# A transformer block on eight cores: where the first FFN's weights are cast and stored, and when the last FFN's are cast

## The chip, the cores and the metric

The kernel runs on all 8 cores of one Trainium2 chip. Each core works on its own share and none waits for another. The metric is the device time in microseconds of the slowest core. All times are of one launch.

## The reference, cut to what matters

One block: a first FFN, a mixer of latent attention and a state-space part, cross attention with a memory, and a second FFN. All inputs and weights are float32. What the change touches are the two FFNs:

```
x = x + 0.5 * swiglu(rms_norm(x, ffn1_norm), ffn1_w_gate, ffn1_w_up, ffn1_w_down)
...
x = x + 0.5 * swiglu(rms_norm(x, ffn2_norm), ffn2_w_gate, ffn2_w_up, ffn2_w_down)

swiglu(h, w_gate, w_up, w_down) = (silu(h @ w_gate) * (h @ w_up)) @ w_down
```

The model width is 1024, the FFN's inner width 2752. All matmuls take bf16 operands, so each weight has to be turned from float32 into bf16 once per core.

## The kernel before, in words

Each core handles one sequence of 4096 tokens in the first FFN, in 8 passes (p, 0 to 7) of 512 tokens. This is stage A (a_pe, a_act, a_dve, a_sp, a_pool: one function for each engine). Stage C is attention and state-space mixer, stage D the cross attention and the second FFN, in 4 passes (8 to 11) over the core's own 2048 tokens.

A pass reads all of the FFN's weights. It has 22 "gu" steps (f, 0 to 21): 8 matmuls for gate (L347) and 8 for up (L353), the last step gate only. Then 8 "down" steps (d, 0 to 7) of 22 matmuls each (L366). The weights come as tiles: `wgu` holds 6 gu tiles (NS = 6) and `wd` holds 3 down tiles. A tile's slot is free for the next tile when the matmuls that read it are done. Between the FFN's steps the engines do the projections of the pass before ("sides": kr, ckv, cq, u, kn, v, q), and in passes 2 to 5 tables for the mixer on DVE and ACT.

The order on every engine is written out in order_a: a list of steps that each engine's function walks through, taking those that it has work in. A DMA is issued by SP (a_sp, with its own loops over p, f and d) or by GpSimd (a_pool). Both block: an engine that waits for a semaphore ahead of a DMA issues nothing behind it. Only the transfers issued by GpSimd turn float32 into bf16 on the way (queue q0 in the profile); SP's run on q1.

What happens to the weights before the change:

- Pass 0: GpSimd loads each tile from the float32 weights with a cast (cast_wgu, L1168, and cast_wd, L1174), all 22 gu and 8 down tiles ahead of everything else it has to do. SP waits for each to land and stores the bf16 tile to a copy in DRAM, `wguB` (L1108) or `wdB` (L1126). A slot may be filled again once its matmuls are done and its store has landed.
- Passes 1 to 7: SP loads the tiles from the bf16 copy (load_wgu, L411, and load_wd, L422).
- GpSimd then loads `w_in`, `w_ukv` and `w_uq` (L1186 to L1188), and walks order_a for its stores of intermediate results (x1D, uD, KnD, krD, VD, QnD, QrD) and for the "cast2" steps: 30 pieces of the second FFN's weights, cast from DRAM to DRAM (L1216, L1218), six in each of passes 1 to 5.

Of the kernel before, what the change touches and what calls it, by code (L numbers as in the profile page):

```python
# [17 lines left out]
NF = 22  # L18
WGU = 21 * 2048 + 1024
NS = 6  # L20
# [123 lines left out]
    return out  # L144


def order_a():
    out = [("sq1", 0, k) for k in range(8)] + [("n1sum", 0), ("h", 0)]
    piece = 0
    for c in range(8):  # L150
        gu, dn, late = {}, {}, {}
        if c:
            gu, dn, _ = post_sides(c - 1)
        else:
            gu = FIRST_SIDE
        if c >= 2:
            late = post_sides(c - 2)[2]
        tables = table_sides(c - 2) if 2 <= c < 6 else {}
        for f in range(NF):
            out.append(("gu", c, f))  # L160
            out += late.get(f, []) + gu.get(f, []) + tables.get(f, [])
            if c < 7 and f >= 14:
                out.append(("sq1", c + 1, f - 14))
            if c and f % 5 == 4 and piece < 30:
                out.append(("cast2", c, f, piece))
                piece += 1
        if c < 7:
            out += [("n1sum", c + 1), ("h", c + 1)]
        for d in range(8):
            out.append(("down", c, d))  # L170
            out += dn.get(d, [])
            if c and d in (1, 5) and piece < 30:
                out.append(("cast2", c, NF - 1, piece))
                piece += 1
    gu, dn, late = post_sides(7)
    was = post_sides(6)[2]
    for f in range(NF):
        out += was.get(f, []) + gu.get(f, [])
    for d in range(8):
# [64 lines left out]
def emit(nc, known, stack):  # L244
# [71 lines left out]
    F = {}  # L316
# [80 lines left out]
    def gu_cols(f):  # L397
        return f * 2048, 2048 if f < NF - 1 else 1024

    def load_wgu(e, w, sc, i):  # L400

        p, f = 8 * sc + i // NF, i % NF
        s = i % NS
        c0, n = gu_cols(f)
        if i >= NS:
            w.wait_ge(*w.at("up", 8 * sc + (i - NS) // NF, (i - NS) % NF))
            if sc == 0 and i - NS < NF:
                w.wait_ge(*w.at("wgu_st", i - NS))
        if sc == 0:
            w.wait_ge(*w.at("wgu_st", f))  # L410
        e.dma_start(out=F["wgu"][:, s, 0:n], in_=wguB[sc][:, c0:c0 + n]).then_inc(*dma["wgu_in%d" % s].up("wgu", p, f))  # L411

    def load_wd(e, w, sc, i):
        p, d = 8 * sc + i // 8, i % 8
        s = i % 3
        if i >= 3:
            w.wait_ge(*w.at("down", 8 * sc + (i - 3) // 8, (i - 3) % 8))
            if sc == 0 and i - 3 < 8:
                w.wait_ge(*w.at("wd_st", i - 3))
        if sc == 0:  # L420
# [677 lines left out]
    def a_sp(e, w):  # L1098
# [3 lines left out]
        for p in range(8):  # L1102
            for f in range(NF):
                i = p * NF + f
                if p == 0:
                    c0, n = gu_cols(f)
                    w.wait_ge(*w.at("wgu", 0, f))
                    e.dma_start(out=wguB[0][:, c0:c0 + n], in_=F["wgu"][:, f % NS, 0:n]).then_inc(*dma["wgu_out%d" % (f % NS)].up("wgu_st", f))  # L1108
                if i + NS >= NF and i + NS < 8 * NF:
                    load_wgu(e, w, 0, i + NS)  # L1110
                if f == 5 and p < 7:
                    if p:
                        w.wait_ge(*w.at("st_own", p - 1))
                        w.wait_ge(*w.at("hb2", p - 1, 7))
                    e.dma_start(out=F["xs"][(p + 1) % 2][:, :, :], in_=xTv[:, p + 1, :, :]).then_inc(*dma["x_in%d" % ((p + 1) % 2)].up("x", p + 1))
                if f == 1 and p:
                    load_pos(e, w, p - 1)
                if f == 6 and 2 <= p < 6:
                    load_tables(e, w, p - 2)
                if f == NF - 1 and 2 <= p < 6:  # L1120
                    store_tables(e, w, p - 2)
            for d in range(8):
                i = p * 8 + d
                if p == 0:
                    w.wait_ge(*w.at("wd", 0, d))
                    e.dma_start(out=wdB[0][:, d, :].rearrange("p (f c) -> p f c", c=128), in_=F["wd"][:, d % 3, :, :]  # L1126
                                ).then_inc(*dma["wd_out%d" % (d % 3)].up("wd_st", d))
                if i + 3 >= 8 and i + 3 < 64:
                    load_wd(e, w, 0, i + 3)
        load_pos(e, w, 7)  # L1130

# [28 lines left out]
        e.dma_start(out=posi[:, :], in_=pos_d[:, c * 512:(c + 1) * 512]).then_inc(*dma["pos_in"].up("pos", c))  # L1160

    def a_pool(e, w):
        def cast_wgu(f):
            c0, n = gu_cols(f)
            if f >= NS:
                w.wait_ge(*w.at("up", 0, f - NS))
                w.wait_ge(*w.at("wgu_st", f - NS))
            e.dma_start(out=F["wgu"][:, f % NS, 0:n], in_=wgu_d[0][:, c0:c0 + n]).then_inc(*dma["wgu_cast%d" % (f % NS)].up("wgu", 0, f))  # L1168

        def cast_wd(d):  # L1170
            if d >= 3:
                w.wait_ge(*w.at("down", 0, d - 3))
                w.wait_ge(*w.at("wd_st", d - 3))
            e.dma_start(out=F["wd"][:, d % 3, :, :], in_=wd_d[0][:, d, :].rearrange("p (f c) -> p f c", c=128)  # L1174
                        ).then_inc(*dma["wd_cast%d" % (d % 3)].up("wd", 0, d))
        for f in range(NF):
            cast_wgu(f)
            if f == 1:
                e.dma_start(out=wkv[:, :, :], in_=W["w_xkv"].rearrange("p (k f) -> p k f", k=8)).then_inc(*dma["wkv_in"].up("wkv"))
            if f >= NF - 3:  # L1180
                cast_wd(f - (NF - 3))
        for d in range(3, 8):
            cast_wd(d)
        for k in ends_m:
            w.wait_ge(*w.at(*k))
        e.dma_start(out=w_in[:, :, :], in_=W["w_in"].rearrange("p (k f) -> p k f", k=8)).then_inc(*dma["win_in"].up("w_in"))  # L1186
        e.dma_start(out=w_ukv[:, :, :], in_=W["w_ukv"].rearrange("p (k f) -> p k f", k=2)).then_inc(*dma["wukv_in"].up("w_ukv"))
        e.dma_start(out=w_uq[:, :, :], in_=W["w_uq"].rearrange("p (k f) -> p k f", k=3)).then_inc(*dma["wuq_in"].up("w_uq"))  # L1188
        for it in order_a():
            kind = it[0]  # L1190
            c = it[1] if len(it) > 1 else None
            if kind == "st_own":
                w.wait_ge(*w.at("res", c, 7))
                e.dma_start(out=x1D[:, :, c * 256:(c + 1) * 256], in_=F["xs"][c % 2][:, :, 0:256]).then_inc(*dma["own_out"].up(*it))
            elif kind == "st_u":
# [931 lines left out]
```

## Time and profile before

| What | us |
|---|---|
| median of 3 runs | 2742.78 (2734.0 to 2864.98) |
| the profiled execution | 2740.41 |
| its span on the slowest core (core 7) | 2738.9 |
| spans of the 8 cores | 2716.4 to 2738.9 |
| PE busy | 2223.0 (81%) |
| DVE, ACT, GpSimd busy | 1076.7, 894.0, 202.0 |

The rows shown below are of core 7, in microseconds from the start of its span. The profile's own time is within 2.4 us of the median, so terms read from it may be set against either. "MB" is a million bytes; for a casting DMA it counts the bf16 side, which is half of what is read.

### The profile page before, as it was taken

To read this page: it belongs to the slowest core of one execution; us is meant where nothing else is said; L and a number is where in the kernel's file an instruction comes from. 1 tells how busy PE (TensorE), PEld (TensorE's weight loads), DVE (VectorE), ACT (ScalarE), POOL (GpSimd) and SP (SyncE) were. 2 spreads that over 40 slices of the span, in tenths; PEclk is the share of its full clock that TensorE was granted. 3 is DMA by queue.
4 is the path that set the end of the run, shared out by engine and by line. 5 is a ranking of instruction groups with operands and counts; after the bars stand their busy time and mean duration, and the time that the engine had idled before them with its cause. 6 is when DMAs were issued, how large, how long until landed. Compare 5 with 4: busy or idle time off the path is not lost.

```text
span 2738.9 us, 30162 instructions; the slowest of 8 cores (2716.4 to 2738.9 us)
## 1 busy us (share of the span) xinstructions
PE 2223.0 (81%) x10004; PEld 914.6 (33%) x10004; DVE 1076.7 (39%) x2198; ACT 894.0 (33%) x1490; POOL 202.0 (7%) x296
## 2 busy tenths in 40 slices
PE   5767998797897987999995377888355998999997
PEld 2323433343342332444432122222021443444443
DVE  2112245546446355424234265543143344343421
ACT  2312343332332423334234243443333233332310
POOL 1100000000000000000000353320000000000000
PEclk9978999999999998999996679898677999999999
DMA  9989655464564655545321833321532335363352
GB/s 205 217 199 227 159 160 160 124 192 111 149 188 104 175 155 141 164 147 154 102 92 39 262 84 72 84 61 17 94 123 77 96 110 175 107 189 97 108 166 84
DMA packets 158919, 367.68 MB, mean 134 GB/s; under 512 B 62896, under 2 KB 78896, under 8 KB 156464
## 3 DMA queue, kind: packets, MB, share of 16 engines
q1 hardware_dynamic: 137520, 282.12, 35.3%
q0 software_dynamic: 21248, 83.64, 14.5%
q8 instruction: 83, 1.36, 0.2%
q14 instruction: 68, 0.56, 0.1%
HBM read 343.03 MB, written 84.53 MB: 156 GB/s over the span
## 4 chain that ended last, share of the span: by engine, by line
PE 49%; DVE 16%; DMA 13%; ACT 8%; SPq 6%; issue 6%; POOL 1%; DVEq 0%; ACTq 0%; POOLq 0%
PE ps L366 12%; PE ps L347 10%; PE ps L353 8%; SPq L1304 3%; DMA wguB<-wgu 3%; DMA wgu<-i_ffn_wgu 3%; PE ps L1752 2%; DMA wdB<-wd 2%; PE ps L1419 2%; PE ps L1395 2%; DVE hs L920 1%; DVE act L389 1%; DMA mixc<-i_mixc 1%; SPq L1329 1%; ACT sil L377 1%
## 5 line engine op out<-in xcount | busy, mean ns | idle before, releaser
L347 PE MATMUL ps<-hbf,wgu 128*128 128x512 bf16 x1408 | 360.6, 402 | 109.6 <-DVE act L389 80.1
L366 PE MATMUL ps<-act,wd 128*128 128x512 bf16 (+1 forms) x1408 | 330.2, 387 | 24.1 <-DMA wd<-i_ffn_wd 24.1
L353 PE MATMUL ps<-hbf,wgu 128*128 128x512 bf16 x1344 | 326.3, 387 | 0.0
L389 DVE TENSOR_TENSOR act<-ps,sil 128x512 bf16<-128x512 f32 (+1 forms) x176 | 121.5, 690 | 412.0 <-PE ps L353 227.1
L347 PEld LDWEIGHTS ps<-hbf,wgu 128*128 128x128 bf16 x1408 | 139.6, 102 | 300.5 <-issue 175.7
L1511 ACT ACTIVATE PT<-ps 128x1024 bf16<-128x1024 f32 (+3 forms) x160 | 142.9, 894 | 265.0 <-PE ps L1398 264.8
L366 PEld LDWEIGHTS ps<-act,wd 128*128 128x128 bf16 (+1 forms) x1408 | 138.1, 99 | 215.1 <-issue 70.6
L353 PEld LDWEIGHTS ps<-hbf,wgu 128*128 128x128 bf16 x1344 | 134.4, 100 | 168.8 <-issue 24.7
L347 PE MATMUL ps<-hbf_d,wgu_d 128*128 128x512 bf16 x704 | 172.1, 389 | 14.8 <-DVE hbf_d L1919 14.8
L377 ACT ACTIVATE sil<-ps 128x512 f32<-128x512 f32 (+1 forms) x176 | 104.2, 592 | 187.5 <-PE ps L347 182.8
L366 PE MATMUL ps<-act_d,wd_d 128*128 128x512 bf16 x704 | 160.1, 380 | 0.0
L353 PE MATMUL ps<-hbf_d,wgu_d 128*128 128x512 bf16 x672 | 159.5, 380 | 0.0
L389 DVE TENSOR_TENSOR act_d<-ps,sil_d 128x512 bf16<-128x512 f32 x88 | 60.8, 697 | 205.8 <-PE ps L353 160.8
L673 ACT ACTIVATE hs<-xs 128x512 bf16<-128x512 f32 x64 | 40.3, 629 | 297.8 <-DVE xs L394 297.8
L1395 PE MATMUL ps<-Qa,Ka 128*128 128x512 bf16 (+3 forms) x320 | 96.5, 387 | 49.0 <-DMA Va<-VD 27.2
L1419 PE MATMUL ps<-PT,Va 128*128 128x512 bf16 (+3 forms) x320 | 94.7, 380 | 45.6 <-DVE PT L1567 20.2
L394 DVE SCALAR_TENSOR_TENSOR xs<-ps,xs 128x512 f32<-128x512 f32 x64 | 44.2, 691 | 184.1 <-PE ps L366 183.7
L347 PEld LDWEIGHTS ps<-hbf_d,wgu_d 128*128 128x128 bf16 x704 | 70.3, 100 | 103.3 <-issue 26.4
L366 PEld LDWEIGHTS ps<-act_d,wd_d 128*128 128x128 bf16 x704 | 67.6, 98 | 93.3 <-issue 17.6
L353 PEld LDWEIGHTS ps<-hbf_d,wgu_d 128*128 128x128 bf16 x672 | 66.0, 98 | 80.3 <-issue 2.3
L1837 ACT ACTIVATE hs_d<-xs_d 128x512 bf16<-128x512 f32 x64 | 40.3, 630 | 160.5 <-DVE xs_d L1907 160.5
L1752 PE MATMUL ps<-ycat,w_o 128*128 128x512 bf16 x256 | 67.3, 416 | 26.9 <-DVE ycat L1896 26.9
(307 smaller groups left out, 2654.1 us busy)
## 6 DMA issues: line engine op xcount, KB each, us to landing
wgu<-wguB SPq DMA_DIRECT2D x147, 512.0 KB, 4.2
wgu_d<-wguB SPq DMA_DIRECT2D x84, 512.0 KB, 3.6
wd<-wdB SPq DMA_DIRECT2D x56, 704.0 KB, 4.7
wd_d<-wdB SPq DMA_DIRECT2D x32, 704.0 KB, 4.2
xs<-i_xT SPq DMA_DIRECT2D x8, 2048.0 KB, 12.3
wgu<-i_ffn_wgu POOLq DMA_DIRECT2D x21, 512.0 KB, 18.3
wguB<-wgu SPq DMA_DIRECT2D x21, 512.0 KB, 16.6
wguB<-i_ffn_wgu POOLq DMA_DIRECT2D x21, 512.0 KB, 7.3
```

What stands on the lines that cost most here:

```text
L347: i = e.matmul(pg, lhsT=wt[:, k, 0:128], rhs=F["hbf"][:, k, :], start=k == 0, stop=k == 7)
L353: i = e.matmul(pu, lhsT=wt[:, k, 128:256], rhs=F["hbf"][:, k, :], start=k == 0, stop=k == 7)
L366: i = e.matmul(P[d % 4], lhsT=F["wd"][0:fs, s, f, :], rhs=F["act"][0:fs, f, :], start=f == 0, stop=f == NF - 1)
L377: e.activation(out=F["sil"][0:fs, f % 2, :], in_=P[2 * f % 4][0:fs, :], func=AF.Silu).then_inc(*ACs.up("sil", p, f))
L389: e.tensor_tensor(out=F["act"][0:fs, f, :], in0=up, in1=F["sil"][0:fs, f % 2, :], op=ALU.mult).then_inc(*DVs.up("act", p, f))
L394: e.scalar_tensor_tensor(out=x[:, d, :], in0=P[d % 4], scalar=0.5, in1=x[:, d, :], op0=ALU.mult, op1=ALU.add).then_inc(*DVs.up("res", p, d))
L673: e.activation(out=hs[:, d, :], in_=F["xs"][c % 2][:, d, :], func=AF.Square).then_inc(*ACs.up("sqx", c, d))
L1304: e.dma_start(out=yD[c, :, :, m, t, k, :].rearrange("g h j -> h g j"), in_=yev[16 * k:16 * k + 16, :, t, 32 * m:32 * m + 32]).then_inc(*dm ...
L1395: e.matmul(P[b + z][:, c0:512], lhsT=Ka[:, kb // 4, 2 * hp + z, ks], rhs=Qa[:, m % 2, 2 * hp + z, c0:512], start=True, stop=False)
L1419: e.matmul(P[4 + z][:, c0:512], lhsT=Va[:, kb, h * 128:(h + 1) * 128], rhs=PT[:, s, z, c0:512], start=i == 0, stop=i == ln - 1)
L1511: e.activation(out=PT[:, n % 4, :, c0:512], in_=PS[:, b:b + 2, c0:512], func=AF.Exp, scale=SCALE).then_inc(*ACs.up("exp", n))
L1752: i = e.matmul(b, lhsT=w_o[:, k, d * 128:(d + 1) * 128], rhs=ycat[:, k, :], start=k == 0, stop=k == 7)
```

## The change

It has four parts.

1. Passes 0 and 1, and the odd tiles of pass 2, load their gu and down tiles from the float32 weights with a cast (from_f32), issued by GpSimd. The other tiles are loaded by SP from the bf16 copy as before.
2. The bf16 copy is stored in pass 1 (even tiles) and pass 2 (odd tiles) instead of in pass 0 (stored_in). Nothing is stored in pass 0.
3. GpSimd no longer issues all casts of pass 0 first. It walks order_a from the start and issues a tile's load at the step whose matmuls free its slot. `wkv` comes behind six gu tiles instead of two, the first three down tiles at step f = 8, and `w_in`, `w_ukv`, `w_uq` at step f = 19 of pass 0, ahead of down tiles 3 to 7.
4. The cast2 pieces lie in passes 3 to 7 instead of 1 to 5, again six a pass.

```diff
+def from_f32(p, i):
+
+    return p < 2 or p == 2 and i % 2 == 1
+
+
+def stored_in(i):
+
+    return 1 + i % 2
...
-            if c and f % 5 == 4 and piece < 30:
+            if c >= 3 and f % 5 == 4 and piece < 30:
...
-            if c and d in (1, 5) and piece < 30:
+            if c >= 3 and d in (1, 5) and piece < 30:
...
         if i >= NS:
             w.wait_ge(*w.at("up", 8 * sc + (i - NS) // NF, (i - NS) % NF))
-            if sc == 0 and i - NS < NF:
-                w.wait_ge(*w.at("wgu_st", i - NS))
+            if sc == 0 and (i - NS) // NF == stored_in((i - NS) % NF):
+                w.wait_ge(*w.at("wgu_st", (i - NS) % NF))
+        if sc == 0 and from_f32(p, f):
+            e.dma_start(out=F["wgu"][:, s, 0:n], in_=wgu_d[0][:, c0:c0 + n]).then_inc(*dma["wgu_cast%d" % s].up("wgu", p, f))
+            return
...
-                if p == 0:
+                if p == stored_in(f):
                     c0, n = gu_cols(f)
-                    w.wait_ge(*w.at("wgu", 0, f))
-                    e.dma_start(out=wguB[0][:, c0:c0 + n], in_=F["wgu"][:, f % NS, 0:n]).then_inc(*dma["wgu_out%d" % (f % NS)].up("wgu_st", f))
-                if i + NS >= NF and i + NS < 8 * NF:
+                    w.wait_ge(*w.at("wgu", p, f))
+                    e.dma_start(out=wguB[0][:, c0:c0 + n], in_=F["wgu"][:, i % NS, 0:n]).then_inc(*dma["wgu_out%d" % (i % NS)].up("wgu_st", f))
+                if i + NS < 8 * NF and not from_f32((i + NS) // NF, (i + NS) % NF):
                     load_wgu(e, w, 0, i + NS)
...
+        for f in range(NS):
+            load_wgu(e, w, 0, f)
+        e.dma_start(out=wkv[:, :, :], in_=W["w_xkv"].rearrange("p (k f) -> p k f", k=8)).then_inc(*dma["wkv_in"].up("wkv"))
         for it in order_a():
             kind = it[0]
             c = it[1] if len(it) > 1 else None
-            if kind == "st_own":
+            if kind == "gu":
+                i = c * NF + it[2] + NS
+                if i < 8 * NF and from_f32(i // NF, i % NF):
+                    load_wgu(e, w, 0, i)
+                if c == 0 and it[2] == 8:
+                    for d in range(3):
+                        load_wd(e, w, 0, d)
+                if c == 0 and it[2] == 19:
+                    for k in ends_m:
+                        w.wait_ge(*w.at(*k))
+                    e.dma_start(out=w_in[:, :, :], in_=W["w_in"].rearrange("p (k f) -> p k f", k=8)).then_inc(*dma["win_in"].up("w_in"))
```

The down tiles are treated in the same way in load_wd, a_sp and a_pool.

GpSimd's issues before, from the program's first DMA to the first cast2 pieces of pass 1 (`wgu<-i_ffn1_wgu` is a cast of a gu tile, 128x2048 elements, `wd<-i_ffn1_wd` of a down tile, 128x2816):

```order
L1168 DMA wgu<-i_ffn1_wgu 128x2048 x2
L1179 DMA wkv<-i_w_xkv 128x8192
L1168 DMA wgu<-i_ffn1_wgu 128x2048 x18
L1174 DMA wd<-i_ffn1_wd 128x2816
L1168 DMA wgu<-i_ffn1_wgu 128x2048
L1174 DMA wd<-i_ffn1_wd 128x2816
L1168 DMA wgu<-i_ffn1_wgu 128x1024
L1174 DMA wd<-i_ffn1_wd 128x2816 x6
L1186 DMA w_in<-i_w_in 128x10240
L1187 DMA w_ukv<-i_w_ukv 128x2048
L1188 DMA w_uq<-i_w_uq 128x3072
L1194 DMA x1D<-xs0 1024x1x256
```

The same place with the change, pass 0 and the first steps of pass 1:

```order
L420 DMA wgu<-i_ffn1_wgu 128x2048 x6
L1182 DMA wkv<-i_w_xkv 128x8192
L420 DMA wgu<-i_ffn1_wgu 128x2048 x9
L434 DMA wd<-i_ffn1_wd 128x2816 x3
L420 DMA wgu<-i_ffn1_wgu 128x2048 x6
L420 DMA wgu<-i_ffn1_wgu 128x1024
L420 DMA wgu<-i_ffn1_wgu 128x2048 x4
L1196 DMA w_in<-i_w_in 128x10240
L1197 DMA w_ukv<-i_w_ukv 128x2048
L1198 DMA w_uq<-i_w_uq 128x3072
L420 DMA wgu<-i_ffn1_wgu 128x2048 x2
L434 DMA wd<-i_ffn1_wd 128x2816 x8
```

Six gu tiles of pass 1 (the four and the two around `w_in`) and, in the last row, three down tiles of pass 1 now stand in this queue; the other weights' loads have moved ahead of down tiles 3 to 7 of pass 0.

SP's issues before, from the first store of a gu tile to the last store of a down tile (`wguB1<-wgu` is a store, `wgu<-wguB1` a load of pass 1):

```order
L1108 DMA wguB1<-wgu 128x2048 x6
L1115 DMA xs1<-i_xT 128x4096
L1108 DMA wguB1<-wgu 128x2048 x11
L411 DMA wgu<-wguB1 128x2048
...
L1126 DMA wdB1<-wd 128x2816 x6
L422 DMA wd<-wdB1 128x2816
L1126 DMA wdB1<-wd 128x2816
L422 DMA wd<-wdB1 128x2816
L1126 DMA wdB1<-wd 128x2816
L422 DMA wd<-wdB1 128x2816
L411 DMA wgu<-wguB1 128x2048 x2
```

And with the change, where the same stretch of the queue lies in pass 1:

```order
L1132 DMA xs1<-i_xT 128x4096
L1125 DMA wguB1<-wgu 128x2048
L1177 DMA posi<-i_pos 128x512
L1125 DMA wguB1<-wgu 128x2048 x2
L1132 DMA xs0<-i_xT 128x4096
L1125 DMA wguB1<-wgu 128x2048 x6
L424 DMA wgu<-wguB1 128x2048
L1125 DMA wguB1<-wgu 128x2048
L424 DMA wgu<-wguB1 128x2048
L1125 DMA wguB1<-wgu 128x2048
L424 DMA wgu<-wguB1 128x2048
L1143 DMA wdB1<-wd 128x2816 x3
```

The 22 stores of gu tiles ahead of pass 1's first load have become 11 in pass 1, the load of the second input tile `xs1` has moved to the program's start, and no gu tile of pass 1 stands behind a store of a down tile any more.

## Rows read from the trace of the kernel before

**Rows 1.** Windows by pass: length, engines' busy time, granted clock, DMA share, GB/s.

```profile
core 7: us, PE busy (x) PEld busy (x) DVE busy (x) ACT busy (x) POOL busy (x), PEclk, DMA share, GB/s
0.00:221.00 221.00, 143.00 (x595) 59.59 (x595) 36.37 (x62) 54.89 (x86) 18.39 (x38) 0.88 0.96 206
221.00:388.00 167.00, 147.06 (x671) 65.47 (x671) 52.20 (x85) 51.02 (x91) 5.89 (x10) 0.94 0.69 178
388.00:570.00 182.00, 152.50 (x689) 66.46 (x688) 94.77 (x264) 62.98 (x125) 7.67 (x13) 0.96 0.54 151
...
1126.00:1260.00 134.00, 127.95 (x580) 56.87 (x579) 47.49 (x79) 46.98 (x84) 3.34 (x5) 0.97 0.51 151
1260.00:1430.00 170.00, 163.14 (x769) 74.08 (x767) 60.35 (x104) 58.03 (x109) 6.39 (x11) 0.99 0.38 113
```

**Rows 2.** Waits, 0 to 270 us: us in total, times, longest.

```profile
POOL wgu L1168 <- DMA wguB<-wgu: 89.1, 12, 33.1
POOL wd L1174 <- DMA wdB<-wd: 72.0, 5, 50.8
...
PE ps L366 <- DMA wd<-i_ffn_wd: 24.1, 2, 19.0
...
PE ps L347 <- DMA wgu<-i_ffn_wgu: 21.9, 12, 6.1
```

**Rows 3.** Timeline of PE, passes 0 and 1: start, us, instructions, idle before.

```profile
30.14 3.55 PE L347 MATMUL ps<-hbf,wgu 128*128 128x512 bf16 x8 [7.32 <-DVE hbf L913]
...
152.28 15.30 PE L366 MATMUL ps<-act,wd 128*128 128x512 bf16 x66
186.59 16.87 PE L366 MATMUL ps<-act,wd 128*128 128x512 bf16 x66 [19.01 <-DMA wd<-i_ffn_wd]
208.51 12.89 PE L366 MATMUL ps<-act,wd 128*128 128x512 bf16 x44 [5.05 <-DMA wd<-i_ffn_wd]
221.33 1.90 PE L347 MATMUL ps<-hbf,wgu 128*128 128x512 bf16 x8
...
266.54 3.57 PE L347 MATMUL ps<-hbf,wgu 128*128 128x512 bf16 x8 [15.70 <-DVE act L389]
```

**Rows 4.** Timeline of PE, pass 1 from its seventh gu step to pass 2.

```profile
269.90 3.17 PE L353 MATMUL ps<-hbf,wgu 128*128 128x512 bf16 x8
...
335.80 5.01 PE L366 MATMUL ps<-act,wd 128*128 128x512 bf16 x22
...
388.45 1.89 PE L347 MATMUL ps<-hbf,wgu 128*128 128x512 bf16 x8
```

**Rows 5.** Timeline of SP's issues around the start of pass 1.

```profile
234.89 0.32 SPq L422 DMA_DIRECT2D wd<-wdB  x1
...
250.98 0.32 SPq L422 DMA_DIRECT2D wd<-wdB  x1
251.39 2.23 SPq L411 DMA_DIRECT2D wgu<-wguB  x2
```

**Rows 6.** DMA of the first 222 us: queues (packets, MB, share), then issues (KB, us to landing).

```profile
q0 software_dynamic: 4538, 20.65, 62.1%
q1 hardware_dynamic: 5634, 24.94, 33.5%
...
wgu<-i_ffn_wgu POOLq DMA_DIRECT2D x21, 512.0 KB, 18.3
...
wd<-i_ffn_wd POOLq DMA_DIRECT2D x8, 704.0 KB, 16.0
...
w_in<-i_w_in POOLq DMA_DIRECT2D x1, 2560.0 KB, 33.7
```

**Rows 7.** DMA queues from 181 to 188 us, when only casts moved.

```profile
q0 software_dynamic: 188, 0.97, 97.8%
```

**Rows 8.** DMA queues from 14 to 40 us.

```profile
q0 software_dynamic: 462, 3.25, 79.1%
```

More of the change, by code:

```diff
@@ L417, in load_wd @@
             w.wait_ge(*w.at("down", 8 * sc + (i - 3) // 8, (i - 3) % 8))
-            if sc == 0 and i - 3 < 8:
-                w.wait_ge(*w.at("wd_st", i - 3))
+            if sc == 0 and (i - 3) // 8 == stored_in((i - 3) % 8):
+                w.wait_ge(*w.at("wd_st", (i - 3) % 8))
+        if sc == 0 and from_f32(p, d):
+            e.dma_start(out=F["wd"][:, s, :, :], in_=wd_d[0][:, d, :].rearrange("p (f c) -> p f c", c=128)
+                        ).then_inc(*dma["wd_cast%d" % s].up("wd", p, d))
+            return
         if sc == 0:
@@ L1123, in a_sp @@
                 i = p * 8 + d
[L1124 to L1128, printed above, removed]
+                if p == stored_in(d):
+                    w.wait_ge(*w.at("wd", p, d))
+                    e.dma_start(out=wdB[0][:, d, :].rearrange("p (f c) -> p f c", c=128), in_=F["wd"][:, i % 3, :, :]
+                                ).then_inc(*dma["wd_out%d" % (i % 3)].up("wd_st", d))
+                if i + 3 < 64 and not from_f32((i + 3) // 8, (i + 3) % 8):
                     load_wd(e, w, 0, i + 3)
@@ L1162, in a_pool @@
     def a_pool(e, w):
[L1163 to L1188, printed above, removed]
+        for f in range(NS):
+            load_wgu(e, w, 0, f)
+        e.dma_start(out=wkv[:, :, :], in_=W["w_xkv"].rearrange("p (k f) -> p k f", k=8)).then_inc(*dma["wkv_in"].up("wkv"))
         for it in order_a():
@@ L1191, in a_pool @@
             c = it[1] if len(it) > 1 else None
-            if kind == "st_own":
+            if kind == "gu":
[9 more added lines that the diff above has]
+                    e.dma_start(out=w_in[:, :, :], in_=W["w_in"].rearrange("p (k f) -> p k f", k=8)).then_inc(*dma["win_in"].up("w_in"))
+                    e.dma_start(out=w_ukv[:, :, :], in_=W["w_ukv"].rearrange("p (k f) -> p k f", k=2)).then_inc(*dma["wukv_in"].up("w_ukv"))
+                    e.dma_start(out=w_uq[:, :, :], in_=W["w_uq"].rearrange("p (k f) -> p k f", k=3)).then_inc(*dma["wuq_in"].up("w_uq"))
+            elif kind == "down":
+                i = c * 8 + it[2] + 3
+                if i < 64 and from_f32(i // 8, i % 8):
+                    load_wd(e, w, 0, i)
+            elif kind == "st_own":
                 w.wait_ge(*w.at("res", c, 7))
```

## The prediction

> **What bounds the kernel now.** I read the windows by pass first. In pass 0 (0 to 221 us) the DMA engines are busy 0.96 of the time and PE 143.0 of 221 us [rows 1]; in pass 1 the DMA share is 0.69 and in pass 2 0.54, while PE is busy 147 of 167 and 152.5 of 182 us [rows 1]. So pass 0 is bound by DMA, and the later ones are not. Pass 2 (3 to 5 are like it) takes longer than pass 1 because DVE and ACT make tables beside it: DVE is 94.8 us busy against 52.2.
>
> The waits then say what the DMA time goes into. GpSimd stands 89.1 us before casts of gu tiles and 72.0 us before casts of down tiles, each time for the store of the tile that was in the slot [rows 2]. PE loses 21.9 us in twelve short waits for gu tiles (one tile's cast behind another's store), and in the down steps it stands 19.01 and 5.05 us for down tiles [rows 2, 3]. Pass 1 starts at 221.33. Then its seventh gu step starts only at 266.54, after 15.70 us of idling [rows 3]: the profile names DVE, which was done, but SP's timeline shows the true cause. SP issued a down tile's load at 234.89 and the next at 250.98, each behind the store of the same tile, and only at 251.39 the gu loads of pass 1 that stand behind them [rows 5]. PE then restarts slowly: its first two groups of 8 matmuls take 3.57 and 3.17 us [rows 3, 4] where one takes 1.89 [rows 4], 3.0 us more. So the stores cost time in two places: they fill the DMA engines in pass 0, and they hold SP at the start of pass 1.
>
> **Prices.** In the first 222 us q0 carries only casts: 20.65 MB in 62.1% of 222 us = 137.9 us, so 6.68 us per MB (150 GB/s, counted on the bf16 side). q1 (stores, plain loads) moved 24.94 MB in 33.5% = 74.4 us, so 2.98 us per MB [rows 6]. The shares add up (to 0.956), so times of the two queues may be added. The sum 212 us leaves 10 us of the 222 in which nothing moved, mostly where SP stood. The cast's price has two bounds: 0.97 MB in 97.8% of 7 us, 7.1 us per MB [rows 7], and 3.25 MB in 79.1% of 26 us, 6.3 us per MB [rows 8]. I take 6.68, the one with the most bytes behind it. A gu tile is 512 KB = 0.524 MB and so 3.5 us of casting, a down tile 704 KB = 0.721 MB [rows 6] and 4.8 us. A down step's 22 matmuls take 5.01 us [rows 4], 0.22 each, so a gu step's 16 take 3.5: the casts of a pass keep up with PE, with hardly a margin. Sizes of the other transfers are elements of the tensor times its bytes, as w_in, 128 x 10240 x 2 = 2.62 MB, the 2560 KB of its row [rows 6].
>
> The Trainium skill (HBM Reference, Specifications) gives a core some 358 GB/s of HBM when both cores of a pair stream. Counted by what is read, a cast at 150 GB/s reads 300 GB/s, below that; by the page it would cost 5.6 us per MB. Rows 7, 8 and the whole of pass 0 lie on the slow side of it.
>
> **The change, part by part: pass 0.** Its end is set by the last down tile, which now lands behind everything that is in q0 ahead of it. In q0: 17.04 MB of tiles (21.5 gu, 8 down), wkv 2.10, w_in, w_ukv and w_uq 3.93 (they now stand ahead of down tiles 3 to 7, so all of them count), and six gu tiles of pass 1, 3.15. Together 26.2 MB x 6.68 = 175 us. The queue never runs empty: until step f = 14 four or five tiles are waiting in it, since PE frees a slot at least every 4 to 5 us, and wkv and the first down tiles (2.16 MB) put it behind. On q1: two input tiles 4.19, memory and constants 1.17, three stores of pass 1's even tiles 1.57, which SP can do as soon as they land; 6.9 MB x 2.98 = 21 us. With 4 us for the start and gaps (2 of them before the first byte) tile 7 lands at 200. PE then needs its 22 matmuls, 5 us, and about 2 us for the landing and a slow start: pass 1 starts at 207 instead of 221.3, a gain of 14 us. The bounds: at 7.1 us per MB the casts take 186 us and pass 1 starts at 218 (gain 3); at 6.3 it is 165 us and 197 (gain 24).
>
> PE will not be even: after down tile 2 it waits for w_in and the others (26 us of queue) and tile 3, one wait of some 30 us. It costs nothing beyond the sum.
>
> **Pass 1.** The stall at its seventh step goes: its tiles are cast by GpSimd, issued when pass 1's first steps free the slots, and SP has no store of pass 0 left. That gives 15.7 + 3.0 = 18.7 us, if the tiles come in time. What is late next is q0. From 200 us on it needs for the rest of pass 1: 15.5 gu tiles 8.13 MB, 8 down tiles 5.77, three gu tiles of pass 2 1.57: 15.5 MB x 6.68 = 103 us. Plain transfers: x1D and uD 1.57, stores of 8 even gu tiles 4.19 and 4 down tiles 2.88, the next input 2.10, positions 0.26, three bf16 loads 1.57: 12.6 MB x 2.98 = 38 us. Sum 141 us, ready at 341. PE's pass took 167.1 us (221.33 to 388.45 [rows 3, 4]), without the stall 148.4, so it ends at 355 and needs its last down tile at about 350. A margin of 9 us: DMA stays hidden, closely. At 7.1 us per MB the sum is 148 us from 211 on, still ahead of 218 + 148. Bounds for this part: the full 18.7, and below, the slower rival.
>
> GpSimd now has stores between its casts that wait: x1D (0.5 MB ahead of the next input), uD at step 13, KnD at down step 4, whose landing it waits for. Each stands at a step whose data PE has just made, and six gu slots (17 us) or two down steps (12 us) lie between a free slot and its next use, so I cost them at nothing. If that cover is gone, each costs its transfer, some 3 to 7 us. SP's input load waits for x1D behind up to three casts, which delays the stores of tiles 6 and 8 by about 15 us; tile 12 needs that slot, with PE still 10 us away from it.
>
> **Pass 2.** 8.4 MB of casts (56 us), 8.4 MB of stores and 8.7 MB of loads (51 us), some 8 MB of other transfers (24 us): 131 us of DMA in a pass of 182 us. Nothing is late; nothing is gained, since no weight was late before.
>
> **Cast2.** Twelve pieces leave passes 1 and 2, where they were no part of a wait of PE. They go to passes 6 and 7: 4 gu and 8 down pieces, 7.9 MB x 6.68 = 53 us over 304 us in which the DMA share is 0.38 to 0.51 [rows 1]. At nothing. GpSimd has no first-FFN weight to load there, and stage D, which reads the copy, comes after the whole of stage C.
>
> **The sum.** 14.3 + 18.7 = 33 us. 2740.4 - 33 = 2707; the median of the runs lies 2.4 us above the profiled execution, so 2709, between 2721 and 2700 with the two bounds of the cast's price.
>
> **The rivals.**
>
> A, casts go faster than now, since no stores disturb them. For it: rows 8, and the range of 6.3 to 7.1 by stretch. Against it: the one stretch with casts alone is the slowest [rows 7]. At 5.5 us per MB, as far below rows 8 as rows 8 lie below rows 7, the casts of pass 0 take 144 us, pass 1 starts at 144 + 25 + 7 = 176, and the time is 2743 - 45 - 19 = 2679. The HBM share of the Trainium skill (HBM Reference, Specifications) would put the casts at nearly this price.
>
> B, slower: the weights of pass 1 come late, because DMA-bound casting has moved from one pass to two. For it: a cast took 18.3 us from issue to landing for a gu tile and 16.0 us for a down tile in pass 0 [rows 6], and the cover is 17 and 12 us. The place is the down steps of pass 1 and the last ten gu steps, which have no sides. If pass 1 goes as pass 0 did, 30.14 to 221.33, it takes 191 us and ends at 398 instead of 388.5, and the odd tiles of pass 2 add up to 5: 2743 + 10 + 5 = 2758. It decides from the point where issue to landing of a down tile exceeds 12 us. Against it: those 16.0 us hold a queue filled by w_in and full stores; the DMA sum of pass 1 is 141 of 148 us.
>
> C, no gain: casts at 7.1 us per MB (gain 3 us) and half the cover in pass 1 gone, so that waits of 1 to 2 us at most steps take back the 18.7: about 2740.
>
> **How the numbers follow.** Chances: the forecast with its bounds (2695 to 2725) 0.60; A 0.13; B 0.15; C 0.12. The time is that of the likeliest, 2709. The range: down to A's 2680, up to 2745, which takes in C and leaves out most of B. About 2% (55 us) is what a measurement of this kernel can tell from no change. Faster by over 2% needs a time below 2688: A, with a little less than its chance and some of the forecast's edge, 0.13. Slower by over 2% (over 2797) is beyond B, 0.03. The rest, 0.84, is within 2%.
>
> **What would show it.** Right: no store in the first 120 us; q0 at 6.5 to 6.9 us per MB over pass 0; pass 0 with one wait of PE for a down tile of 25 to 35 us in its fourth down step; pass 1's first matmul at 203 to 212; no wait of over 3 us for `wgu` or `wd` in pass 1; pass 2 starting 30 to 36 us earlier than at 388.45; the same distances from there on. Wrong: a start of pass 1 before 195 (price of casts), waits for `wd` in pass 1's down steps adding up to over 10 us (B), or a later start of stage C than the shift of pass 2 explains.

## The result

The changed kernel takes 2700.31 us, median of 4 runs (2693.94 to 2704.75), against 2738.39 us for the kernel before in the same comparison: ratio 0.9869, 95% interval 0.9831 to 0.9907. A second comparison on another occasion gave 0.9862 (0.9832 to 0.9891). By the ratio that is 36 us, within 2%; forecast were 2709 us and 33 us. The profiled execution took 2699.81 us, span 2698.3 us on core 4. Runs disturbed by a lower granted clock on one die are left out of the ratios (of the eight in the second comparison only two are left), and so is the profile of that second comparison.

From the page of the profile after, the engines' busy times and the queues:

```profile
PE 2202.6 (82%) x9807; PEld 913.8 (34%) x10004; DVE 1078.2 (40%) x2198; ACT 894.2 (33%) x1490; POOL 225.5 (8%) x341
...
q1 hardware_dynamic: 131040, 256.69, 32.6%
q0 software_dynamic: 27728, 109.07, 20.5%
```

The queues show that the change does what it says: 25.4 MB moved from q1 to q0, casts in place of plain loads. DVE and ACT are busy as long as before. Of the 39.6 us that stage A became shorter (table below, mean of the cores), 27 are idle time of PE and 13 are busy time. That PE is busy for less fits the waits that are gone: behind a long wait its first group of 8 matmuls takes 3.57 us where 1.89 is usual.

Where it went is read from PE's timeline: each pass starts with the first gate group behind a down step. The table is worked out from PE's timelines, as means over the eight cores of the profiled execution (us):

| kernel | pass 1 starts | pass 1 | pass 2 starts | pass 2 | passes 3 to 5 | passes 6, 7 | end of stage A |
|---|---|---|---|---|---|---|---|
| before | 219.0 | 169.2 | 388.2 | 183.1 | 553.4 | 298.9 | 1423.5 |
| changed | 197.7 | 149.6 | 347.2 | 190.7 | 547.8 | 298.2 | 1383.9 |
| difference | -21.3 | -19.6 | -41.0 | +7.6 | -5.6 | -0.7 | -39.6 |

Four terms, one of them a loss. First, PE in passes 0 to 2 of core 4 after: start, length, instructions, idle before (the first three rows answer to [rows 3]; the first groups of passes 1 and 2 start at 196.86 and 344.92).

```profile
29.65 3.57 PE L357 MATMUL ps<-hbf,wgu 128*128 128x512 bf16 x8 [7.32 <-DVE hbf L930]
...
98.36 3.57 PE L357 MATMUL ps<-hbf,wgu 128*128 128x512 bf16 x8 [6.98 <-DMA wgu<-i_ffn_wgu]
...
169.47 27.46 PE L376 MATMUL ps<-act,wd 128*128 128x512 bf16 x108 [24.55 <-DMA wd<-i_ffn_wd]
...
196.86 1.47 PE L357 MATMUL ps<-hbf,wgu 128*128 128x512 bf16 x5
...
344.92 1.24 PE L357 MATMUL ps<-hbf,wgu 128*128 128x512 bf16 x5
```

One wait of 6.98 us for a gu tile, one of 24.55 us for a down tile in the fourth down step, then, on this core, no wait for a weight up to pass 2 (the longest on any core is 3.3 us, for a down tile on core 0). The stall of 15.70 us of [rows 3] is gone.

The DMA queues of the same core over the first 192 us (packets, MB, share), which answer to [rows 6]:

```profile
q0 software_dynamic: 5809, 26.49, 85.0%
q1 hardware_dynamic: 1152, 7.20, 11.9%
```

85.0% of 192 us for 26.49 MB are 6.16 us per MB, not the 6.68 of [rows 6]. The amount is what the prediction listed (26.2 MB).

Over passes 0 and 1 together the queues show what the change does to the DMA engines. First the kernel before (core 7, 0 to 388.45 us), then the changed one (core 4, 0 to 344.92 us):

```profile
q0 software_dynamic: 6400, 28.58, 45.9%
q1 hardware_dynamic: 10697, 46.63, 38.0%
```

```profile
q0 software_dynamic: 10403, 44.69, 79.5%
q1 hardware_dynamic: 3600, 18.67, 16.0%
```

Before, 0.84 of 388 us are 326 us of work for the engines; now 0.955 of 345 us are 329. The work of the two passes did not shrink: q0 has 96 us more of it, q1 92 us less. It is spread better. Windows of the kernel before, from the start of pass 1 on (columns as in [rows 1], the share of the DMA engines is the last number but one), then pass 1 with the change:

```profile
221.33:274.00 52.67, 36.66 (x155) 15.79 (x155) 15.81 (x24) 13.11 (x19) 1.42 (x2) 0.81 0.93 237
274.00:388.45 114.45, 110.52 (x522) 49.98 (x520) 36.81 (x62) 37.91 (x72) 4.47 (x8) 1.00 0.58 152
```

```profile
196.86:344.92 148.06, 142.01 (x660) 64.89 (x674) 52.34 (x86) 51.43 (x91) 16.51 (x30) 1.00 0.94 196
```

Before, the engines had time to spare only in the last 114 us of pass 1, where they were busy 0.58. Now they are busy 0.94 of the whole of it.

And the loss in pass 2. Waits of core 4 from 345 to 536 us:

```profile
POOL wgu L420 <- DMA wguB<-wgu: 41.1, 5, 12.5
...
DVE ckvn L984 <- DMA stripD<-strip: 6.3, 1, 6.3
...
ACT L785 <- DMA mixc<-i_mixc: 5.5, 1, 5.5
...
PE ps L602 <- DVE ckvn L984: 5.3, 1, 5.3
```

SP's issues there, at the end of pass 2's gu steps:

```profile
470.88 0.39 SPq L1125 DMA_DIRECT2D wguB<-wgu  x1
475.00 0.32 SPq L424 DMA_DIRECT2D wgu<-wguB  x1
475.41 0.39 SPq L1158 DMA_DIRECT2D rotD<-V  x1
475.84 7.62 SPq L1162 DMA_DIRECT2D L1D<-L1b  x16
...
484.04 0.39 SPq L1168 DMA_DIRECT2D stripD<-strip  x1
```

SP issues the store of pass 2's last tile at 470.88, when PE has begun the step that reads it, and then stands 3.7 us until that store has landed, before it may load into the slot. Behind it stand the table stores: the last of them (stripD) is issued 139.1 us into the pass. For comparison, the same two places in the kernel before (SP of core 7):

```profile
514.77 0.38 SPq L1141 DMA_DIRECT2D rotD<-V  x1
...
524.61 0.38 SPq L1151 DMA_DIRECT2D stripD<-strip  x1
```

There stripD is issued 136.2 us into the pass ([rows 4] give its start, 388.45), and it lands in less than half the time. The two transfers, from issue to landing (KB, us), changed kernel first:

```profile
stripD<-strip SPq DMA_DIRECT2D x1, 124.0 KB, 7.9
```

```profile
stripD<-strip SPq DMA_DIRECT2D x1, 124.0 KB, 3.1
```

DVE may write ckvn, which shares its place in SBUF with the tables, only when the stores have landed, and PE waits for ckvn. In the mean of the cores stripD lands 147.1 us into the pass instead of 140.1, and PE's wait for ckvn is 6.6 us instead of 2.2. With that, PE's idle time accounts for 4.7 of the 7.6 us; the other 2.9 are busy time of PE, at a granted clock of 0.92 instead of 0.94.

### The profile page after: what moved, and what is told of

It reads as the page before. It is cut to its first block, busy times and chain, and to the rows that moved or that the text cites. A ratio compares the mean times of both kernels' runs of the same rounds, so it can differ in the third digit from the quotient of the medians.

```text
span 2698.3 us, 29967 instructions; the slowest of 8 cores (2673.9 to 2698.3 us)
## 1 busy us (share of the span) xinstructions
PE 2202.6 (82%) x9807; PEld 913.8 (34%) x10004; DVE 1078.2 (40%) x2198; ACT 894.2 (33%) x1490; POOL 225.5 (8%) x341
## 4 chain that ended last, share of the span: by engine, by line
PE 54%; DVE 16%; ACT 8%; DMA 8%; SPq 6%; issue 6%; POOL 1%; DVEq 0%; ACTq 0%; POOLq 0%
PE ps L376 13%; PE ps L357 11%; PE ps L363 10%; SPq L1315 3%; PE ps L1763 2%; DMA wgu<-i_ffn_wgu 2%; DVE hs L937 2%; PE ps L1430 2%; PE ps L1406 1%; DMA mixc<-i_mixc 1%; DVE act L399 1%; DMA wd<-i_ffn_wd 1%; SPq L1340 1%; PE ps L584 1%; PE ps L1777 1%
## 5 line engine op out<-in xcount | busy, mean ns | idle before, releaser
L357 PE MATMUL ps<-hbf,wgu 128*128 128x512 bf16 x1368 | 351.1, 398 | 79.4 <-DVE act L399 58.1
L376 PE MATMUL ps<-act,wd 128*128 128x512 bf16 (+1 forms) x1379 | 328.3, 388 | 26.3 <-DMA wd<-i_ffn_wd 24.6
L363 PE MATMUL ps<-hbf,wgu 128*128 128x512 bf16 x1320 | 323.0, 387 | 2.0 <-issue 0.9
L363 PEld LDWEIGHTS ps<-hbf,wgu 128*128 128x128 bf16 x1344 | 134.7, 100 | 169.4 <-issue 19.1
L357 PE MATMUL ps<-hbf_d,wgu_d 128*128 128x512 bf16 x693 | 169.2, 386 | 15.7 <-DVE hbf_d L1930 15.1
L376 PE MATMUL ps<-act_d,wd_d 128*128 128x512 bf16 (+1 forms) x689 | 158.7, 380 | 1.2 <-issue 0.2
L1430 PE MATMUL ps<-PT,Va 128*128 128x512 bf16 (+3 forms) x306 | 94.6, 391 | 48.2 <-DVE PT L1575 21.8
## 6 DMA issues: line engine op xcount, KB each, us to landing
xs<-i_xT SPq DMA_DIRECT2D x8, 2048.0 KB, 12.5
```

The source lines that it names most:

```text
L357: i = e.matmul(pg, lhsT=wt[:, k, 0:128], rhs=F["hbf"][:, k, :], start=k == 0, stop=k == 7)
L363: i = e.matmul(pu, lhsT=wt[:, k, 128:256], rhs=F["hbf"][:, k, :], start=k == 0, stop=k == 7)
L376: i = e.matmul(P[d % 4], lhsT=F["wd"][0:fs, s, f, :], rhs=F["act"][0:fs, f, :], start=f == 0, stop=f == NF - 1)
L1430: e.matmul(P[4 + z][:, c0:512], lhsT=Va[:, kb, h * 128:(h + 1) * 128], rhs=PT[:, s, z, c0:512], start=i == 0, stop=i == ln - 1)
```

## The experiments

Nine kernels were made; with repeats there were twelve runs. Ratios are to the kernel before in the same comparison, and the times of the passes are means over the cores of one profiled execution each.

| kernel | ratio (95% interval) | pass 1 starts | pass 1 | pass 2 starts | pass 2 | passes 3 to 5 |
|---|---|---|---|---|---|---|
| e1 before, cast2 late | 0.9955 (0.9939 to 0.9971) | 220.8 | 164.7 | 385.5 | 181.4 | 548.7 |
| e2 changed, cast2 early | 0.9969 (0.9953 to 0.9986) | 197.7 | 169.4 | 367.0 | 197.6 | 551.4 |
| e3 before, down loads later | 0.9969 (0.9952 to 0.9986) | 220.1 | 163.7 | 383.9 | 183.2 | 554.4 |
| e4 changed, stores in pass 0 | 0.9982 (0.997 to 0.9994) | 241.0 | 149.1 | 390.1 | 183.6 | 548.1 |
| e5 changed, w_in last | 0.9836 (0.9809 to 0.9863) | 171.4 | 168.1 | 339.5 | 189.8 | 548.0 |
| e6 changed, all stores in pass 1 | 0.9955 (0.9934 to 0.9976) | 201.5 | 170.5 | 372.0 | 181.6 | 549.1 |
| e7 changed, stores ahead | 0.9822 (0.9789 to 0.9856) | 196.1 | 148.3 | 344.4 | 186.0 | 547.6 |
| e8 e5 and e7 in one | 0.9829 (0.9789 to 0.9868) | 171.5 | 170.9 | 342.4 | 184.3 | 545.9 |
| e9 before, w_in first | 1.0019 (0.9998 to 1.0039) | 238.4 | 148.7 | 387.1 | 183.3 | 551.1 |

### The cast2 pieces alone (e1)

```diff
-            if c and f % 5 == 4 and piece < 30:
+            if c >= 3 and f % 5 == 4 and piece < 30:
...
-            if c and d in (1, 5) and piece < 30:
+            if c >= 3 and d in (1, 5) and piece < 30:
```

> The kernel before, with only the cast2 pieces moved to passes 3 to 7. Theory (the cast2 pieces were hidden in passes 1 and 2 and are hidden in 6 and 7): starts of passes 1, 2 and 3 as before, time within 4 us of before. Rival (part of the 40 us comes from this move, since in passes 4 and 5 smaller pieces now stand beside the table stores): passes 3 to 5 together 5 to 6 us shorter than before, as in the changed kernel (547.8 against 553.4 us, mean of the cores), and the time 4 to 8 us below before.

The move alone gave 0.9955, 12 us. Pass 1 starts 1.8 us later, but is 4.5 us shorter, pass 2 1.7, passes 3 to 5 4.7; stage A ends 9.7 us earlier. I had costed it at nothing, and my theory falls; the rival's range for the time (4 to 8 us) was too small as well. In pass 1 the explanation is at hand: the pass still starts on the backlog of pass 0 (below), and its stall is 13.9 us instead of 17.3 in the mean of the cores; one cast of a gu tile less ahead of it, 3.5 us at the price of [rows 6], fits that. Why passes 4 and 5 gain 2 us each, where other pieces (gu in place of down ones) stand at the same steps, is not shown by any run.

### The changed kernel with the pieces early (e2)

The same two lines of the changed kernel, set back to `if c and`.

> The changed kernel with the cast2 pieces back in passes 1 to 5. Pass 1 then has 3.9 MB more of casts (5 gu pieces and 1 down piece or so, 20 to 24 us of DMA engines at 6.2 us per MB) on top of some 141 us of DMA in 148. Theory (pass 1 has a DMA margin of about 9 us and no more): pass 1 becomes 8 to 15 us longer, pass 2 a few us, the time 10 to 20 us above the changed kernel. Rival (the margin is wider than I worked out, since casts are cheaper): pass 1 within 3 us of 148, the time within 5 us of the changed kernel.

Pass 1 became 19.8 us longer than in the changed kernel and pass 2 another 6.9: more than I gave it. Waits of the slowest core from 197 to 367 us (its own pass 1 is 198.5 to 373.5):

```profile
POOL wgu L420 <- DMA wguB<-wgu: 41.3, 3, 22.0
...
POOL wd L434 <- DMA wdB<-wd: 25.3, 2, 18.5
PE ps L357 <- DMA wgu<-i_ffn_wgu: 12.5, 4, 4.8
```

PE now waits for gu tiles, and GpSimd stands for stores up to 22 us. So the margin in pass 1 is real and small, and once it is used up, GpSimd's queue adds waits of its own. The four corners, read together: weights alone 0.9969, cast2 alone 0.9955, both 0.9869. The parts help each other: the sum of the two alone would be 0.76%, both give 1.31%. The intervals of the ratios alone do not settle that (0.93 to 1.69% for both), but the passes say the same: stage A ends 8.9 us earlier with the weights alone, 9.7 with cast2 alone, and 39.6 with both.

### What held pass 1 before: SP's queue or the engines' backlog (e3, e9, e5)

The kernel before with two loads of down tiles moved behind gu loads in SP's queue:

```diff
-                if i + 3 >= 8 and i + 3 < 64:
+                if i + 3 >= 8 and i + 3 < 64 and i + 3 not in (9, 10):
                     load_wd(e, w, 0, i + 3)
...
+                if f == 5 and p == 1:
+                    load_wd(e, w, 0, 9)
+                    load_wd(e, w, 0, 10)
```

> The kernel before, with the loads of pass 1's second and third down tile moved behind the gu loads of pass 1's first five steps in SP's queue, so that nothing waits for the store of the last down tile ahead of them. Theory (the 15.7 us idle and the slow restart in pass 1 come from SP standing there): pass 1 takes 148 to 151 us instead of 167, everything behind it comes 16 to 19 us earlier, ratio 0.993 to 0.994. Rival (the tiles would be late anyway, since the DMA engines are busy 0.96 with w_in and stores then): the stall shrinks by less than half, pass 1 takes over 158 us.

The gu loads now go out at 225.92 instead of 251.39 [rows 5]. First SP, then PE, then the issues of 195 to 280 us (count, KB, us to landing):

```profile
225.92 5.50 SPq L411 DMA_DIRECT2D wgu<-wguB  x2
```

```profile
265.59 3.57 PE L347 MATMUL ps<-hbf,wgu 128*128 128x512 bf16 x8 [14.13 <-DVE act L389]
```

```profile
wgu<-wguB SPq DMA_DIRECT2D x9, 512.0 KB, 22.8
w_in<-i_w_in POOLq DMA_DIRECT2D x1, 2560.0 KB, 32.9
...
x1D<-xs POOLq DMA_DIRECT2D x1, 1024.0 KB, 33.3
w_uq<-i_w_uq POOLq DMA_DIRECT2D x1, 768.0 KB, 46.4
...
posi<-i_pos SPq DMA_DIRECT2D x1, 256.0 KB, 29.1
```

The loads go out 25 us earlier and take longer to land: 22.8 us in the middle, against 8.6 in the same stretch of the kernel before and 4.2 over the whole of it. Over the eight cores the stall is 12.5 us instead of 17.3 (14.13 is the longest here, 15.70 of [rows 3] the shortest there), and pass 1 is 5.5 us shorter, where 16 to 19 were expected. My theory falls: SP's order was worth some 5 us, and the larger part of the stall stayed, with the DMA engines full.

Nor were the gu tiles the last thing that PE waited for. In the kernel before (core 7) one issue of SP and two instructions of DVE show the chain:

```profile
253.77 0.33 SPq L1160 DMA_DIRECT2D posi<-i_pos  x1
```

```profile
261.67 0.49 DVE L926 TENSOR_SCALAR ang<-posi,consts 128x512 f32<-128x512 int32 x1 [22.52 <-DMA posi<-i_pos]
```

```profile
265.70 0.69 DVE L389 TENSOR_TENSOR act<-ps,sil 128x512 bf16<-128x512 f32 x1 [1.49 <-ACT sil L377]
```

The positions of pass 0's tokens (posi) are loaded behind pass 1's first two gu loads. In the order of DVE and ACT the work on them (the table of the rotation, L926 to L934 and L696) stands ahead of the fifth gu step's result (act, L389), and PE's seventh step waits for that result: this is the DVE that the row of PE names. The first gu tile had landed at 258.3, the positions at 261.6, and PE went on at 266.54. On all 24 core timelines of before, e1 and e3 PE goes on 4.87 us after DVE starts on the positions. In e3 (core 4) they were issued at 231.57, 22 us earlier than there, and took 29.1 us to land (last of the issues above).

In the changed kernel they are issued at 118.2 and landed by 128.2 (core 4), far ahead of their use. What an earlier load of the positions alone would be worth in the kernel before, no run shows.

The counterpart, w_in and its neighbours ahead of down tiles 3 to 7, in the kernel before:

```diff
+        for k in ends_m:
+            w.wait_ge(*w.at(*k))
+        e.dma_start(out=w_in[:, :, :], in_=W["w_in"].rearrange("p (k f) -> p k f", k=8)).then_inc(*dma["win_in"].up("w_in"))
...
         for d in range(3, 8):
             cast_wd(d)
-        for k in ends_m:
-            w.wait_ge(*w.at(*k))
```

> The kernel before, with w_in, w_ukv and w_uq issued ahead of down tiles 3 to 7 of pass 0, as the change has them; nothing else. Theory (the stall in pass 1 is backlog of the DMA engines and w_in its largest piece; moving it only moves the wait): pass 1 starts 15 to 25 us later than at 219, takes 148 to 155 us instead of 169, and pass 2 starts within 4 us of 388. Rival (the stall comes from SP's queue standing at the stores of the last down tiles): pass 1 still takes over 163 us and all behind it is 15 to 25 us later.

PE of this kernel, core 1: the down steps of pass 0, the start of pass 1, the start of pass 2.

```profile
208.72 16.67 PE L366 MATMUL ps<-act,wd 128*128 128x512 bf16 x66 [44.47 <-DMA wd<-i_ffn_wd]
229.57 11.53 PE L366 MATMUL ps<-act,wd 128*128 128x512 bf16 x44 [4.18 <-DMA wd<-i_ffn_wd]
...
241.03 1.90 PE L347 MATMUL ps<-hbf,wgu 128*128 128x512 bf16 x8
...
389.10 1.89 PE L347 MATMUL ps<-hbf,wgu 128*128 128x512 bf16 x8
```

Pass 1 starts 19.4 us later and takes 148.7 instead of 169.2 us; pass 2 starts at 387.1 against 388.2. The wait moved from pass 1 into pass 0 and its size stayed, with the time (1.0019), and SP's order of issues is the one of before. That shows the mechanism: from the start to some 50 us into pass 1 there is one stretch in which the DMA engines have work nearly without a pause, and the stall in pass 1 was the rest of it, reaching PE by way of the positions.

The same in the changed kernel, w_in behind the last down tile:

```diff
-                if c == 0 and it[2] == 19:
...
             elif kind == "down":
...
+                if c == 0 and it[2] == 4:
+                    for k in ends_m:
+                        w.wait_ge(*w.at(*k))
+                    e.dma_start(out=w_in[:, :, :], in_=W["w_in"].rearrange("p (k f) -> p k f", k=8)).then_inc(*dma["win_in"].up("w_in"))
```

> The changed kernel with w_in, w_ukv and w_uq issued behind the last down tile of pass 0 instead of ahead of down tiles 3 to 7. Theory (the stall of 15.7 us in pass 1 of the kernel before was backlog on the DMA engines, w_in and its neighbours above all, which the change only moved into pass 0): pass 1 starts 24 us earlier, at about 174, but gets a stall of its own at its fourth step and late tiles, and takes 158 to 170 us instead of 150; pass 2 starts 3 to 12 us earlier than 347. Rival (it was SP standing at a down tile's store): pass 1 stays within 4 us of 150, and nearly all of the 24 us are gained, time at 2678.

Pass 1 starts 26.3 us earlier, takes 18.5 us longer, and 7.7 us remain, as the theory said. PE of core 0 in its pass 1:

```profile
205.40 3.57 PE L357 MATMUL ps<-hbf,wgu 128*128 128x512 bf16 x8 [4.84 <-DMA wgu<-i_ffn_wgu]
239.51 1.89 PE L357 MATMUL ps<-hbf,wgu 128*128 128x512 bf16 x8 [2.48 <-DMA wgu<-i_ffn_wgu]
```

The stall comes back as several short waits for tiles: PE is idle 18.7 us of pass 1 (mean of the cores), against 6.3 in the changed kernel and 22.2 before. The positions had landed by 130 us on every core, so this backlog holds PE without them.

### The price of a cast (e4)

```diff
 def stored_in(i):
-    return 1 + i % 2
+    return 0
```

> The changed kernel with all stores of the bf16 copy in pass 0 again (stored_in gives 0), the loads from float32 unchanged. Theory 1 (the casts became cheaper in pass 0, 6.2 instead of 6.7 us per MB, because stores no longer run beside them): the price of the casts in pass 0 goes back to 6.6 to 6.8 us per MB, pass 1 starts at 235 to 250 (26.2 MB of casts and 23 MB of q1 at 3.0). Theory 2 (they became cheaper because GpSimd's queue now always has the next cast in it): the price stays at 6.1 to 6.3 and pass 1 starts at 225 to 235. In both, passes 1 and 2 are free of stores: if the stores and SP's waits for them cost pass 2 its 8 to 9 us, pass 2 takes 182 to 184 us instead of 191.

Queues over the first 235 us of its slowest core:

```profile
q0 software_dynamic: 5771, 26.31, 74.9%
q1 hardware_dynamic: 4608, 20.96, 24.9%
```

74.9% of 235 us for 26.31 MB: 6.69 us per MB, the price of [rows 6] to the digit, with the changed kernel's queue. So it is the stores beside them that make casts dearer, by 9%, and theory 1 holds. The run also gives the worth of part 2 of the change, moving the stores: without it pass 2 starts at 390.1, no earlier than in the kernel before. And pass 2, now without stores but with its casts, takes 183.6 us: the 7 us lost in pass 2 belong to the stores. They hold up SP's queue: here stripD is issued 131.8 us into the pass, against 139.5 in the changed kernel (means).

### Where to store (e6, e7, e8)

All stores in pass 1, no cast in pass 2:

```diff
-    return p < 2 or p == 2 and i % 2 == 1
+    return p < 2
...
-    return 1 + i % 2
+    return 1
```

> The changed kernel with all tiles stored in pass 1 and pass 2 loading only from the bf16 copy. It takes 8.4 MB of casts (52 us) and 8.4 MB of stores out of pass 2 and adds 8.4 MB of stores (24 us) to pass 1, where DMA has 10 to 15 us left. Theory: pass 2 takes 182 to 184 us instead of 191, pass 1 158 to 162 instead of 150, the time within 4 us of the changed kernel. Rival (pass 1 has room since stores are cheap): pass 1 within 3 us of 150 and the time 5 to 8 us below the changed kernel.

Pass 2 is mended (181.6 us), but pass 1 takes 170.5, 8 to 12 us more than I expected, and the time is 0.9955. GpSimd and SP of its slowest core at the end of pass 1's gu steps show what the sum of DMA work left out. GpSimd, then SP:

```profile
326.78 0.53 POOL L434 DMA_DIRECT2D wd<-i_ffn_wd  x1 [44.80 <-DMA wdB<-wd]
```

```profile
319.95 0.32 SPq L424 DMA_DIRECT2D wgu<-wguB  x1
320.36 27.62 SPq L1143 DMA_DIRECT2D wdB<-wd  x6
```

SP reaches the first down tile's store only at 320.36, behind gu loads that each wait for a store; GpSimd, which waits for that store to land, casts no further down tile until 326.78.

Stores of pass 2 one step earlier in SP's queue, ahead of the load that waits for the step before:

```diff
-                if p == stored_in(f):
-                    c0, n = gu_cols(f)
-                    w.wait_ge(*w.at("wgu", p, f))
...
+                for g in ((f,) if p < 2 else (f + 1,)):
+                    if g < NF and p == stored_in(g):
+                        c0, n = gu_cols(g)
+                        j = p * NF + g
+                        w.wait_ge(*w.at("wgu", p, g))
```

(and the same for the down tiles)

> The changed kernel with each store of pass 2 issued one step earlier in SP's queue, ahead of the load that waits for the step before. Theory (pass 2 is 8 us longer because SP issues its stores late, so that GpSimd's casts and SP's own last gu load wait for them to land, and the table stores behind are late): GpSimd's waits for stores in pass 2 fall from 43 us to under 15, the table stores are issued 3 us earlier, pass 2 takes 184 to 187 us instead of 191. Rival (what costs is the DMA engines' load beside the table stores and the mixer constants): pass 2 stays at 189 to 191.

Pass 2 takes 186.0 us, 4.7 less, stripD is issued 5.3 us earlier into it (134.2 instead of 139.5, means), and GpSimd's waits for stores fell to 18.5 us on core 4, not to the 15 that I expected:

```profile
POOL wgu L420 <- DMA wguB<-wgu: 18.5, 2, 11.2
...
PE ps L602 <- DVE ckvn L984: 7.0, 1, 7.0
```

So 4.7 of the 7.6 us came from SP's order. PE's wait for ckvn, behind the table stores, fell only from 6.6 to 4.8 us in the mean (7.0 on this core; 2.2 in the kernel before). The rest is the landing of the table stores, as the rival has it, and the casts beside them account for it: from issue to landing stripD takes 7.6 us in the changed kernel, 7.2 here and 8.0 in e4, where pass 2 has casts and no stores, but 3.4 in the kernel before and 3.3 in e6, where it has neither (means of the cores).

Both edits in one:

> The edits of the two kernels w_in last and stores ahead in one. If their effects are independent, the time is below the changed kernel by the sum of both, 6 to 15 us.

The mean end of stage A fell to 1371.6 us, 12.3 us below the changed kernel's 1383.9 (1376.0 in e5, 1376.4 in e7), somewhat less than the sum of both (15.4). But its ratio, 0.9829, rests on two runs. So the changed kernel and the two best were run once more together:

> The changed kernel again, for a comparison on one chip with the two that follow: ratio 0.983 to 0.990 to before.

> The changed kernel with pass 2's stores one step ahead, again. By its pass 2 (4.7 us shorter) it should be 4 to 6 us below the changed kernel; if its first ratio of 0.9822 was partly luck of the slowest core, the difference is nearer to 4 than to 13 us.

> The changed kernel with stores ahead and w_in last, again. By the starts of the passes (12 us earlier at the end of stage A, mean of the cores) 8 to 13 us below the changed kernel.

They gave 0.9862 (0.9832 to 0.9891), 0.9835 (0.9805 to 0.9864) and 0.9811 (0.9781 to 0.9841). The order is the one of the passes (stage A ends at 1376.0 in e11 and 1371.2 in e12), and the version with both edits is the fastest, about 1.9% below the kernel before; its interval overlaps that of the changed kernel, so by times alone the 0.5% between them is not settled, and each of the three rests on two or three runs.

## Why the prediction was right in sum, and where it was wrong

- **Pass 0 bound by the casts' queue.** Right in the mechanism: 26.49 MB in q0 of 26.2 forecast, a long wait in the fourth down step (24.55 us, forecast 25 to 35), with one of 6.98 us for a gu tile that was not forecast. Pass 1 starts at 196.9 us on core 4 and 199.3 on core 7 instead of 207, outside the 203 to 212 that the prediction named. The term that was mis-sized is the price of a cast: 6.68 us per MB was read in a stretch full of stores; without them it was 6.16, the side of rival A. It stayed short of A's 5.5. On 26 MB that is 14 us, of which the gain shows 7: -21.3 against -14.3. Of the other 7, 2 are more time of q1 (11.9% of 192 us, 23 us for 7.20 MB, where 21 were counted) and some 2 more idle time of the engines; the rest is open.
- **The stall of pass 1.** The size came out (-19.6 against -18.7), but the step failed: "the profile names DVE, which was done, but SP's timeline shows the true cause". DVE was not done. It stood 22.5 us for the positions, and PE's seventh step waited for DVE. SP's late issue of the gu loads was there, but e3 took it away, and 12.5 of 17.3 us of stall stayed. The positions were late because of a backlog on the DMA engines, with w_in's 33 us in it (e3, e9; e5 brings the backlog back without them), and in part because of their place in SP's queue. That the stall went by nearly its forecast size is luck as far as the named cause goes. The gain came because all stores left pass 0 and half of them came to lie in pass 1, where the engines had had time to spare, and not from SP's queue alone. With the wrong cause I forecast pass 0 and pass 1 as separate gains; they are one account.
- **Pass 1's margin.** Forecast 141 us of DMA in 148 and a pass of 148.4; it took 149.6. The queues of core 4 give 17.44 MB in 71.9% and 11.48 MB in 21.8% of 148 us, 139 us in all. The margin was right, with luck in its terms: q0 moved 1.9 MB more than the 15.5 counted, since what GpSimd stores (x1D, uD, KnD, krD) runs there too, and with these plain transfers in it the queue needed 6.1 us per MB, not 6.68. And e2 and e6 show how near rival B was: 2.5 MB more in q0 (e2) or 5.6 MB more in the two queues together (e6) cost this pass 20 us.
- **Pass 2.** "Nothing is late" failed: +7.6 us. The amount of DMA work fitted, but I did not follow SP's queue to its end, where the table stores and what waits for them stand behind the new stores, nor ask how long the table stores take to land beside casts (7.6 us instead of 3.4). This is the kind of wait that the sum of a pass cannot show.
- **Cast2.** "At nothing" failed: the move alone is worth 12 us, and with the other parts more. I had looked only for PE waits with a piece's name on them. Pieces that run beside a backlog are part of it.
- **The sum.** 33 us forecast; -39.6 at the end of stage A, 36 by the ratio. Pass 2 starts 41 us earlier, outside the 30 to 36 that the prediction named. The steps that gained more than forecast (price, cast2) and the one that lost (pass 2) partly cancelled, so that the sum came this near is in part luck. Rival C, no gain, needed casts at 7.1 us per MB; [rows 7], from which I took it, are 7 us of one core, and over some 200 us even the kernels with stores need 6.7.

## What to carry to other kernels

Where DMA is the bound, draw up one account of its work over the whole stretch until the queues run empty. Moving a load inside the stretch only moves the wait (e9, e5). Moving work out of it, to where the engines have time to spare, is what gained: the DMA work of passes 0 and 1 stayed at some 327 us while the two became 41 us shorter. Before the profile's name for a wait is set aside, ask what the named engine itself waited for: here it was the positions, of 256 KB. Before a cause is read from a late issue, look at how long the transfer then takes to land: 22.8 us in e3 instead of 4 said backlog. And follow every queue into which a blocking step is put down to the last thing behind it.

## What the runs showed of the hardware

- A float32 to bf16 cast on GpSimd's queue, with all eight cores casting, moved 1 MB (bf16 side) in 6.16 us with few stores beside it and 6.69 us with 14 MB of stores added: 162 and 149 GB/s written, twice that read.
- The Trainium skill (HBM Reference, Specifications) puts a core's share at some 358 GB/s. Twice 162 is 325 GB/s read in the time that the engines spend on casts, nearer to it than the 300 of the kernel before, and still below. Both queues together moved 60 MB over the 192 us, casts counted by what they read, 313 GB/s; the trace does not reach the page's figure.
- Issue to landing grows with what stands on the engines: a 512 KB load took 4.2 us in the middle over the kernel before, 8.6 us from 195 to 280 us of it, and 22.8 us there in e3, where it was issued some 25 us earlier.
